# The product that picks the experts' numbers moves from VectorE to GpSimd

### What is the reference?

```python
s = einsum('thpd,hpkd->thpk', q, sub_keys)            # two halves of 128 keys each
sv, si = lax.top_k(s, 16)
cand = sv[:, :, 0, :, None] + sv[:, :, 1, None, :]
cidx = si[:, :, 0, :, None] * 128 + si[:, :, 1, None, :]
fv, fi = lax.top_k(cand, 16)
eidx = take_along_axis(cidx, fi, axis=-1)             # the experts' numbers
g = softmax(fv)
u = expert_u[eidx]
w = g * gelu(einsum('thkd,td->thk', u, x))
out = einsum('thk,thkd->td', w, expert_v[eidx])
```

### What does the change do?

The product goes to GpSimd. "experts" on VectorE now ends with the comparison, and a new step "numbers" waits for the product and forms the sum; other steps stand between the two, except at the end of the selection. On GpSimd the eight products of tile 0 stand ahead of all gathers. Those of tile t+1 stand in the loop of tile t, behind the gather of slot o = 4f + 3 for the selections that VectorE does after the dots of four f - 1. Step lengths, and with them the places of the steps, change too.

```diff
--- before.py
+++ after.py
@@ -68,11 +68,15 @@
 
 
 SELECT_AT, SELECT_FOURS = 5, 21
-STEP_LENGTH = {"halves": 4, "sums": 6, "best": 3, "experts": 6}
+
+STEP_LENGTH = {"halves": 4, "sums": 6, "best": 3, "experts": 3, "numbers": 2}
 SELECTION = []
 for k in range(4):
     SELECTION += [("halves", k, l) for l in range(4)]
-    SELECTION += [("sums", k), ("best", k, 0), ("experts", k, 0), ("best", k, 1), ("experts", k, 1)]
+    if k:
+        SELECTION.insert(-3, ("numbers", k - 1, 1))
+    SELECTION += [("sums", k), ("best", k, 0), ("experts", k, 0), ("best", k, 1), ("numbers", k, 0), ("experts", k, 1)]
+SELECTION.append(("numbers", 3, 1))
 DVE_AT = {0: [("norm",)], 1: [("split",)]}
 select_length = sum(STEP_LENGTH[s[0]] for s in SELECTION)
 before = 0
@@ -431,6 +435,8 @@
         halves_done = sem("halves_done")
         g_shift = sem("g_shift")
         g_exp = sem("g_exp")
+        onehot_ready = sem("onehot_ready")
+        number_ready = sem("number_ready")
         eidx_ready = sem("eidx_ready")
         gate_ready = sem("gate_ready")
         turn_psum = sem("turn_psum")
@@ -631,6 +637,13 @@
                                        base=0, pattern=[[-1, 32]], channel_multiplier=1).then_inc(pick_ready, 1)
                 pool.wait_ge(pick_ready, 3)
 
+                def number(t, l):
+                    pool.wait_ge(onehot_ready, H * t + l + 1)
+                    pool.tensor_tensor(onehot, onehot, expert_of[:, l, :].unsqueeze(1).broadcast_to([P, TOPK, CAND]),
+                                       ALU.mult).then_inc(number_ready, 1)
+
+                for l in range(H):
+                    number(0, l)
                 for t in range(NT):
                     pool.wait_ge(routed, t + 1)
                     for o in range(SLOTS):
@@ -648,6 +661,10 @@
                             out=uv[r], out_offset=None, in_=experts,
                             in_offset=bass.IndirectOffsetOnAxis(ap=expert_T[t % 2][:, tok:tok + 1], axis=0))\
                             .then_inc(uv_in[r], 16)
+                        if t + 1 < NT and o % 4 == 3:
+                            for step, *k in DVE_AT.get(o // 4 - 1, ()):
+                                if step == "experts":
+                                    number(t + 1, QSP * k[0] + k[1])
 
 
             @block.scalar
@@ -1043,12 +1060,12 @@
                         l = QSP * k + h
                         ch.mark(dve.tensor_copy(fi[:, l, :], fi_u[:, l, :]))
                         ch.settle()
-                        ch.mark(dve.tensor_tensor(onehot, rank.unsqueeze(1).broadcast_to([P, TOPK, CAND]),
-                                                  fi[:, l, :].unsqueeze(2).broadcast_to([P, TOPK, CAND]), ALU.is_equal))
-                        ch.settle()
-                        ch.mark(dve.tensor_tensor(onehot, onehot,
-                                                  expert_of[:, l, :].unsqueeze(1).broadcast_to([P, TOPK, CAND]), ALU.mult))
-                        ch.settle()
+                        dve.tensor_tensor(onehot, rank.unsqueeze(1).broadcast_to([P, TOPK, CAND]),
+                                          fi[:, l, :].unsqueeze(2).broadcast_to([P, TOPK, CAND]), ALU.is_equal)\
+                           .then_inc(onehot_ready, 1)
+                    if step == "numbers":
+                        l = QSP * k + h
+                        dve.wait_ge(number_ready, H * t + l + 1)
                         dve.tensor_reduce(eidx[:, TOPK * l:TOPK * (l + 1)], onehot, AX_X, ALU.add)\
                            .then_inc(eidx_ready, 1)
                         dve.wait_ge(eidx_ready, H * t + l + 1)
```

### Where does the old version spend its time?

The page is one execution under the profiler, slowest core; times in us unless marked ns, Lnnn a source line. Parts: engine busy times, 40 slices in busy tenths (PEclk is TensorE's granted clock), DMA queues, the critical chain, the costliest instruction groups (busy, mean ns, idle before and its releaser), DMA issues.

```text
span 3744.3 us, 38915 instructions
## 1 busy us (share of the span) xinstructions
PE 2724.3 (73%) x13287; PEld 1001.2 (27%) x13287; DVE 2298.9 (61%) x6107; ACT 718.6 (19%) x2373; POOL 1107.0 (30%) x1179
## 2 busy tenths in 40 slices
PE   6999999867667766776676677667666667766665
PEld 3545556622212211221221222122112212211111
DVE  1333334657756765776677577567757766775444
ACT  1434443311111111111111211111121111111111
POOL 0000000033333333333333333333333333333332
PEclk8999999678777867776877777687777867777676
DMA  5000114299999999999999999999999999999998
GB/s 213 23 29 23 34 36 171 69 380 421 412 417 403 421 420 398 417 414 411 407 415 417 394 421 401 421 407 419 415 399 421 407 419 399 413 420 413 422 421 332
DMA packets 197831, 1282.10 MB, mean 342 GB/s; under 512 B 22784, under 2 KB 26496, under 8 KB 49792
## 3 DMA queue, kind: packets, MB, share of 16 engines
q0 software_dynamic: 165888, 1208.03, 78.6%
q1 hardware_dynamic: 31744, 71.58, 5.4%
HBM read 1260.12 MB, written 12.32 MB: 340 GB/s over the span
## 4 chain that ended last, share of the span: by engine, by line
PE 39%; DMA 35%; DVE 9%; issue 7%; ACT 5%; POOL 4%; SPq 1%; DVEq 0%; POOLq 0%; ACTq 0%
DMA arena<-in_experts,arena 34%; PE PS L1357 14%; PE PS L1173 8%; DVE arena L969 6%; PE PS L1389 6%; POOL arena L647 3%; PE PS L1267 3%; ACT arena L860 3%; PE PS L1157 2%; PE PS L1343 1%; PE PS L1256 1%; PE PS L1216 1%; ACT arena L854 1%; PE PS L1318 1%; DVE arena L1046 1%
## 5 line engine op out<-in xcount | busy, mean ns | idle before, releaser
L969 DVE CUSTOM_DVE_ANT_0 arena<-arena,PS 128x1024 f32<-128x1024 f32 x1152 | 1384.1, 1220 | 929.8 <-DMA arena<-in_experts,arena 510.7
L647 POOL DMA_INDIRECT arena<-in_experts,arena x1152 | 1084.8, 942 | 2004.1 <-PE PS L1357 1617.0
L1343 PE MATMUL PS<-arena 96*128 96x512 bf16 x2304 | 829.4, 459 | 837.0 <-DVE arena L969 789.6
L1357 PE MATMUL PS<-arena 128*32 128x512 f32 x4608 | 914.4, 937 | 116.3 <-ACT arena L860 69.2
L1343 PEld LDWEIGHTS PS<-arena 96*128 96x128 bf16 x2304 | 158.4, 103 | 1549.0 <-DVE arena L969 1308.6
L854 ACT ACTIVATE arena<-arena 128x4 f32<-128x4 f32 x288 | 59.2, 205 | 2082.5 <-DVE arena L969 2076.8
L1357 PEld LDWEIGHTS PS<-arena 128*32 128x32 f32 x4608 | 163.2, 150 | 678.0 <-issue 379.0
L1173 PE MATMUL PS<-arena 128*128 128x512 f32 (+1 forms) x720 | 308.4, 565 | 14.0 <-DMA arena<-in_w_in 8.0
L1389 PEld LDWEIGHTS PS<-arena 128*128 128x128 f32 x2304 | 275.5, 200 | 91.4 <-issue 91.4
L1389 PE MATMUL PS<-arena 128*128 128x128 f32 x2304 | 287.8, 285 | 0.0
L860 ACT ACTIVATE arena<-arena 128x1 f32<-128x1 f32 x1152 | 244.9, 283 | 9.6 <-ACT arena L854 0.3
(11 more groups left out here) (124 smaller groups left out, 1527.8 us busy)
## 6 DMA issues: line engine op xcount, KB each, us to landing
arena<-in_experts,arena POOLq DMA_INDIRECT x1152
arena<-in_w_in SPq DMA_DIRECT2D x8, 1024.0 KB, 11.8
arena<-in_w_query SPq DMA_DIRECT2D x4, 2048.0 KB, 16.0
arena<-arena SPq DMA_DIRECT2D x108, 64.0 KB
arena<-in_xT SPq DMA_DIRECT2D x9, 512.0 KB, 4.0
h_scratch<-arena SPq DMA_DIRECT2D x9, 512.0 KB, 2.7
arena<-h_scratch SPq DMA_DIRECT2D x9, 512.0 KB, 7.8
out<-arena SPq DMA_DIRECT2D x9, 512.0 KB
```

The source lines that it names most:

```text
L647: pool.indirect_dma_start(out=uv[r], out_offset=None, in_=experts, in_offset=bass.IndirectOffsetOnAxis(ap=expert_T[t % 2][:, tok:tok + 1], ...
L969: dve.tensor_tensor_reduce(uv[r][:, 0:D], uv[r][:, 0:D], xb(n), 1.0, 0.0, ALU.mult, ALU.add, a_dot[(n // 4) % 2][:, n % 4:n % 4 + 1]).then ...
L1343: mm = pe.matmul(PS[:, 2 + 2 * (n % 2) + c, :], pick[0:96, j:j + 1].broadcast_to([96, P]), x3[t % 2][0:96, g, 512 * c:512 * c + 512], star ...
L1357: mm = pe.matmul(PS[32 * g:32 * g + 32, ACC + c, :], wz[n % 2][:, g, 31 - f:63 - f], uv[r][:, D + 512 * c:D + 512 * c + 512], start=(f == ...
```

### What were the times without the change?

| | |
|---|---|
| time, median of 3 | 3745.54 us (3741.78 to 3748.05) |
| profiled execution | 3746.12 us, its span 3744.3 us |
| VectorE busy | 2298.9 us (61%) |
| GpSimd busy | 1107.0 us (30%), 1152 gathers 1084.8 us of it |
| TensorE busy | 2724.3 us (73%) |
| gathers | 1208.03 MB in 1152 DMAs |
| HBM, mean over the span | 340 GB/s |

### Did it help?

Change in run time: +0.95%.

The changed kernel took 3780.86 us in the median of four runs (3777.13 to 3787.16), the kernel before 3744.28 us (3741.78 to 3748.05, also four runs): 36.6 us more, a ratio of 1.0095 with a 95% interval of 1.0083 to 1.0108. The profiled execution took 3787.16 us, its span is 3785.3 us, against 3744.3 us before.

A forecast was written before the change was run, and what follows sets the result against it. The prediction took the gathers, with full DMA engines, to bound the expert loop. Nearly nothing returns from VectorE; late gathers lose about 6 us a tile, times eight tiles, 48 us slower: 3790 us, range 3740 to 3850.

The forecast's parts named there:

- the work taken from VectorE: 0.99 us from each of 72 selections, 71 us in all; nearly none was to come back as time.
- the wait above all: GpSimd's wait, after a burst's second gather, for a VectorE step that follows a later dot; the main cost forecast.
- How late a gather leaves: Third gather of a burst of four: 6.5 us late, after 1.2 dot, 1.2 copy and comparison, 1.5 product.
- a search: Where a search precedes, the gather behind the product was to leave 1.3 us later still.
- How much the queue bears: About 3.8 gathers ahead, 9.5 us, less 4.3 us before a gather's transfer: some 5.2 us may be lost.
- five of the eight selections: Per tile, perhaps this many selections fall short by 1 to 2.5 us each, about 6 us a tile.
- where two stand together: Where two selections stand together in a tile, less than the 1 to 2.5 us shortfall was to be lost.
- the first gather: A lone gather in the trace, needing 6.8 us from issue to use, 4.3 us of them before its transfer.
- the number of gathers ahead: Gathers queued ahead of the late one, put at about 3.8, worth 9.5 us.
- The strongest way to the other side: Deeper queue, no gather too late, dips of VectorE's stretches close: about 1 us gained per tile, 3738 us.
- The chances: For the whole kernel's time: faster 0.12, same 0.25, slower 0.63.
- the selection of the first tile: The first eight selections, said to run while nothing waits for them.

### Why was the prediction right?

The main cause: GpSimd, which issues the gathers in order, was given a wait for VectorE, and behind it a product, in the middle of a burst of four gathers. The 64 gathers that follow such a wait left 4.8 to 9.1 us late, 6.9 us in the mean, against the burst's own step of 1.24 us. The DMA engines, which bound the expert loop, ran dry, and the kernel took 3780.86 us instead of 3744.28. With the same product and the same wait put behind the burst's last gather, and nothing else changed, it took 3747.44 us beside 3746.96 us of the kernel before, a ratio of 1.000 (0.999 to 1.001).

- That the work taken from VectorE would bring nothing: right. In the kernel with the product behind the burst VectorE is as relieved as in the changed one, by 72 products of 0.99 us, and it is no faster than before. VectorE is not what the loop waits for.
- That the delay comes from the wait above all, and less from the product: right, with a twist. With the wait alone, the product being VectorE's again, the gathers left 5.9 us late in the mean and the kernel took 3760.38 us, 13.4 us more than before. With the product alone, without the wait, they left 1.6 us late and it took 3746.94 us, nothing more. With both they left 6.9 us late, and it cost 36.6 us. The costs don't add up: the gathers already queued absorb the first microseconds of a delay, and only what goes beyond them is lost, so the product costs nothing by itself and much behind the wait.
- How late a gather leaves, forecast as 6.5 us, and 1.3 us more, so 7.8 us, where a search precedes: right. In the trace the gathers without a search ahead are 5.9 us late in the mean, those with one 7.9 us. The product was forecast at 1.5 us by scaling a longer one of the same engine, and measured 1.74 us.
- The Trainium skill's page "GPSIMD Engine Reference", section "Elementwise — side-by-side cycle accounting", gives some 2.6 cycles per element for an operation on two tensors; at the 1.2 GHz that the section reckons with, an estimate by that page is 1.73 us for 800 elements. This trace agrees for the new product, 1742 ns; for the kernel's other product of 1024 elements the same rule gives 2.22 us, the trace 1895 ns, and there the measurement decides.
- How much the queue bears, forecast as 5.2 us: too little. Of the 64 late gathers 62 were later than that, and if each lost what goes beyond it, the 64 would lose 110 us by this estimate; the span of the profiled execution grew by 41.0 us. The forecast of 6 us a tile and 48 us in all lies near the measured 5.1 us a tile, and near the 36.6 us between the medians, because it let only five of the eight selections of a tile lose anything, and took off again where two stand together: the two errors offset each other, and that the number came so near is in part luck. The figure came from the first gather, 6.8 us from issue to use, 4.3 us of it ahead of its transfer. But in the changed kernel's trace that first dot waits for TensorE (0.49 us), not for the gather, so it bounds the DMA's time only from above. The third gather there is used 10.9 us after the first is issued; three transfers of 2.5 us leave 3.4 us instead of the 4.3 reckoned. That would let the queue bear about 6 us; whether the rest lies in the number of gathers ahead, put at 3.8, stays open.
- That less is lost where two selections stand together: not so in the trace. The eight late gathers of a tile come in four pairs. Take the stretch from 7 us before the first of a pair to 8 us behind the second, the same place of the tile in the kernel before, and the time that the DMA engines left unused in it, summed over the eight tiles. Around the first two pairs, whose gathers leave 8.4 and 5.9 us late in the mean and 10 to 12 us apart, it is 55.4 us, against 5.5 us before. Around the third pair, 8.6 and 6.4 us late but 18 to 20 us apart, it is 16.7 us against 13.0; around the fourth, 5.8 and 6.1 us late and 11 to 12 us apart, 4.3 us against nothing. So most of the loss arises where one late gather follows closely on another that was some 8 us late, presumably because the queue has not filled again by then. (In the rest of the tiles the changed kernel left some 13 us less unused than the kernel before.) This is read from the traces; no run tested it.
- The strongest way to the other side, a queue deep enough for every late gather, with 1 us a tile gained: it nearly holds for the third and fourth pairs, and not for the others; and with the product behind the burst, where hardly any gather came too late, nothing was gained either.
- The chances, 0.63 for slower: the kernel is slower clear of the noise, but by less than one per cent. Anyone who counts differences under 2% as none would call both the forecast 3790 us and the measured time the same, to which only 0.25 was given.
- That the selection of the first tile and the end of the kernel stay as they are: right. The first copy of the experts' numbers starts at 750.6 us in both traces, and the last part takes 366.4 us in both.

### What carries over to other kernels?

An engine that issues transfers in order is not free for other work just because it is busy for only a third of the time: a wait put into its stream delays every transfer behind it. Before work is moved there, compare the time at which its input is ready with the time at which the next transfer must leave, and put it behind the last transfer that can leave now, so that its wait falls into time in which the engine had to wait anyway. A short delay may cost nothing, as the 1.6 us here, but look at delays that follow closely on each other together. And what is taken off an engine that the loop doesn't wait for brought nothing here: 71 us of VectorE for no gain, even where the product's new place cost nothing.

### What was not expected of the hardware?

GpSimd's product didn't disturb VectorE's dots: the 24 dots of the trace that ran almost wholly beside a product took 1.21 to 1.22 us each, as the mean of all of them before (1220 ns). Nothing is shown for VectorE's comparisons and sums, which work on the product's own buffer and so never run beside it. GpSimd's cost per element differs between its two products of f32 with a broadcast factor: 1742 ns for 800 elements, 2.2 ns each, and 1895 ns for 1024, 1.9 ns each.
